# Two changes at the two ends of a decoder-trunk kernel: rows squared by ScalarE with low halves among the copies, and output rows turned feature by feature

## The edit

In the first stretch ScalarE squares each block of rows with an accumulated sum (one instruction a block), in place of GpSimd's square and two folds and VectorE's reduction. VectorE splits the first weight tile after the first copy of `xT`, and makes the low half of feature `k - 2` after the copy of feature `k`. In the last stretch the second half's root comes from ScalarE's logarithm and exponential with one step of refinement on VectorE, as in the other stages, and stands one place later in VectorE's order; TensorE turns the first 128 rows before it spreads that factor and the second 128 after it; the remaining rows and the sample are turned feature by feature as `xT` becomes ready, and the copies and stores are ordered to match.

```diff
--- before.py
+++ after.py
@@ -62,7 +62,9 @@
         ),
     ),
     "scalar": (
-        (),
+        (
+            "row_sums",
+        ),
         (
             "gate_exp", "gate_log", "b_tail_out",
         ),
@@ -85,7 +87,7 @@
     ),
     "gpsimd": (
         (
-            "ident_zero", "ones_ready", "ident_ready", "row_sums_ready",
+            "ident_zero", "ones_ready", "ident_ready", "row_sums_zero",
         ),
         (
             "ab_zeros",
@@ -338,10 +340,9 @@
         rows_s, _ = place("rows_sample", [NS, D_MODEL], F32, at=at_h + PT * D_MODEL * 4)
         gain_rows, _ = place("gain_rows", [DEPTH * 6 * KD, P], F32, at=at_h + (PT + 1) * D_MODEL * 4)
         at_row = at_h + (PT + 2) * D_MODEL * 4
-        row_squares, _ = place("row_squares", [P, 2, D_MODEL], F32, at=at_row)
-        row_parts, _ = place("row_parts", [P, PT + 1, 256], F32, at=at_row + 2 * D_MODEL * 4)
-        row_diag, _ = place("row_diag", [P, T], F32, at=at_row + 4 * D_MODEL * 4)
-        row_small, _ = place("row_small", [P, 3, 8], F32, at=at_row + 5 * D_MODEL * 4)
+        row_squares, _ = place("row_squares", [P, PT + 1, D_MODEL], F32, at=at_row)
+        row_diag, _ = place("row_diag", [P, T], F32, at=at_row + 5 * D_MODEL * 4)
+        row_small, _ = place("row_small", [P, 3, 8], F32, at=at_row + 6 * D_MODEL * 4)
 
         ps = stack.enter_context(nc.psum_tensor("ps", [P, 8, 512], F32))
 
@@ -811,7 +812,7 @@
         def act_y(e, g, y, s, pre):
             per, n_end = per_quad(g), g["first"] + 4 * (g["quads"] - 1)
             name = g["name"]
-            if g["kind"] == "down" and pre:
+            if g["kind"] == "down":
                 e.preload_act_table_set("natural_log_exp_and_others")
 
             def whole(i, j):
@@ -858,7 +859,8 @@
             tail(1)
             if pre:
                 act_pre(e, s + 1, 0, 2, 3)
-                act_y_root(e, s)
+            act_y_root(e, s)
+            if pre:
                 act_pre(e, s + 1, 0, 3, 5)
             act_split(e, n_end + 5, 0, nk_of(n_end + 5))
             if pre:
@@ -961,8 +963,7 @@
         def dve_first_diag(e):
 
             r_, tmp, mean = (row_small[:, x, 0:PT + 1] for x in range(3))
-            e.wait_ge(sem("gpsimd_stage"), nth["row_sums_ready"])
-            chain(e, e.tensor_reduce(mean, row_parts[:, :, :], AX.X, ALU.add))
+            e.wait_ge(sem("scalar_stage"), nth["row_sums"])
             chain(e, e.tensor_scalar(mean, mean, 1.0 / D_MODEL, EPS, ALU.mult, ALU.add))
             dve_rsqrt(e, r_, tmp, mean)
             e.tensor_tensor(row_diag[:, 0:SEQ].rearrange("p (c n) -> p c n", c=PT),
@@ -1066,8 +1067,9 @@
                         dve_y_mean(e, s)
                     if h == 0 and k == 3 and pre:
                         dve_y_root(e, s)
-                    if h == 0 and k == 5 and not pre:
-                        dve_rstd_y(e, s, 1)
+                    if h == 0 and k == KD - 2 and not pre:
+                        dve_y_mean(e, s)
+                        dve_y_root(e, s)
                     if h == 0 and k == 5 and pre:
                         dve_split(e, n_next + 1, 0, KD)
                 if h == 0:
@@ -3166,11 +3168,11 @@
             y_out = io["y_prompt"].rearrange("b (c p) d -> p (b c) d", p=P)
             e.wait_ge(sem("rows_out"), 4)
             e.dma_start(y_out[:, 0:2, :], rows_p[:, 0:2, :]).then_inc(sem("stored"), 16)
-            for c in (2, 3):
-                e.wait_ge(sem("rows_out"), c + 3)
-                e.wait_ge(sem("odd_rows_out"), c - 1)
-                e.dma_start(y_out[:, c, :], rows_p[:, c, :]).then_inc(sem("stored"), 16)
             e.wait_ge(sem("rows_out"), 7)
+            e.dma_start(y_out[:, 2, :], rows_p[:, 2, :]).then_inc(sem("stored"), 16)
+            e.wait_ge(sem("odd_rows_out"), 2)
+            e.dma_start(y_out[:, 3, :], rows_p[:, 3, :]).then_inc(sem("stored"), 16)
+            e.wait_ge(sem("rows_out"), 8)
             e.dma_start(io["y_sample"].rearrange("b t d -> (b t) d"), rows_s[:, :]).then_inc(sem("stored"), 16)
             e.wait_ge(sem("stored"), 16 * (4 + 6 * any(x[0] == "ab" for x in subs)))
             if ("ab", 0, 0) in subs:
@@ -3185,16 +3187,7 @@
             e.wait_ge(sem("gpsimd_stage"), nth["ident_zero"])
             e.affine_select(out=ident[:, :], in_=ident[:, :], compare_op=ALU.not_equal, fill=1.0, base=0,
                             pattern=[[-1, P]], channel_multiplier=1).then_inc(sem("gpsimd_stage"), reached("ident_ready"))
-            mark(e, "pool_small", e.memset(row_parts[:, PT, :], 0.0))
-            e.wait_ge(sem("rows_in"), 48)
-            for c in range(PT + 1):
-                n = P if c < PT else NS
-                rows_c = rows_p[:, c, :] if c < PT else rows_s[:, :]
-                sq = row_squares[0:n, c % 2, :]
-                mark(e, "pool_small", e.tensor_tensor(sq, rows_c, rows_c, ALU.mult))
-                mark(e, "pool_small", e.tensor_tensor(sq[:, 0:512], sq[:, 0:512], sq[:, 512:1024], ALU.add))
-                ins = e.tensor_tensor(row_parts[0:n, c, :], sq[:, 0:256], sq[:, 256:512], ALU.add)
-            ins.then_inc(sem("gpsimd_stage"), reached("row_sums_ready"))
+            e.memset(row_small[:, 2, PT:PT + 1], 0.0).then_inc(sem("gpsimd_stage"), reached("row_sums_zero"))
             for s, (kind, l, w) in enumerate(subs):
                 if kind == "ab":
                     pool_ab(e)
@@ -3225,28 +3218,48 @@
                     pe_ab(e, s)
                 if kind == "c":
                     pe_c(e, s)
-            pe_rows(e, len(subs) - 1, 1)
 
             ends = len(subs)
+
+            def rows_turned(c):
+                for q in range(2):
+                    for k in range(4):
+                        mm = e.transpose(ps[:, 2 * c + q, k * P:(k + 1) * P], xT[:, 4 * q + k, c * P:(c + 1) * P], ident[:, :])
+                    mm.then_inc(sem("rows_psum"), 1)
+
             e.wait_ge(sem("tail_out"), 2 * ends)
-            for c in range(PT):
-                e.wait_ge(sem("x_ready"), KD + 2 * KD * ends - (KD if c < 2 else 0))
-                for q in range(2):
-                    u = 2 * c + q
-                    if u >= 4:
-                        e.wait_ge(sem("rows_out"), u - 3)
-                    for k in range(4):
-                        mm = e.transpose(ps[:, u % 4, k * P:(k + 1) * P], xT[:, 4 * q + k, c * P:(c + 1) * P], ident[:, :])
+            e.wait_ge(sem("x_ready"), 2 * KD * ends)
+            rows_turned(0)
+            pe_rows(e, ends - 1, 1)
+            rows_turned(1)
+            e.wait_ge(sem("rows_out"), 4)
+            for k in range(KD):
+                e.wait_ge(sem("x_ready"), 2 * KD * ends + k + 1)
+                to = slice(k % 4 * P, (k % 4 + 1) * P)
+                for c in (2, 3):
+                    mm = e.transpose(ps[:, 2 * (c - 2) + k // 4, to], xT[:, k, c * P:(c + 1) * P], ident[:, :])
+                    if k == KD - 1:
+                        mm.then_inc(sem("rows_psum"), 1)
+                mm = e.transpose(ps[0:NS, 4 + k // 4, to], xT[:, k, SEQ:T], ident[:, :])
+                if k % 4 == 3:
                     mm.then_inc(sem("rows_psum"), 1)
-            for k in range(KD):
-                mm = e.transpose(ps[0:NS, 4 + k // 4, (k % 4) * P:(k % 4 + 1) * P], xT[:, k, SEQ:T], ident[:, :])
-            mm.then_inc(sem("rows_psum"), 1)
 
         @block.scalar
         def _(e):
+            def rows_squared(c):
+                n, rows_c = (P, rows_p[:, c, :]) if c < PT else (NS, rows_s[:, :])
+                return e.activation(row_squares[0:n, c, :], rows_c, ACT.Square, accum_out=row_small[0:n, 2, c:c + 1])
+
+            e.wait_ge(sem("rows_in"), 48)
+            rows_squared(0)
             act_split(e, 0, 0, KD)
+            rows_squared(1)
+            rows_squared(2)
             e.wait_ge(sem("vector_stage"), nth["gains_ready"])
             act_pre(e, 0, 0, 0, KD)
+            rows_squared(3)
+            e.wait_ge(sem("gpsimd_stage"), nth["row_sums_zero"])
+            rows_squared(PT).then_inc(sem("scalar_stage"), reached("row_sums"))
             act_split(e, 1, 0, KD)
             act_pre(e, 0, 1, 0, KD)
             for s, (kind, l, w) in enumerate(subs):
@@ -3257,11 +3270,16 @@
                     act_ab(e, s)
                 if kind == "c":
                     act_c(e, s)
-            for u in (0, 1, 2, 3, 4, 6):
+            for u in range(4):
                 e.wait_ge(sem("rows_psum"), u + 1)
-                e.copy(rows_p[:, u // 2, 4 * (u % 2) * P:4 * (u % 2 + 1) * P], ps[:, u % 4, :]).then_inc(sem("rows_out"), 1)
-            e.wait_ge(sem("rows_psum"), 2 * PT + 1)
-            e.copy(rows_s[:, :].rearrange("p (a n) -> p a n", a=2), ps[0:NS, 4:6, :]).then_inc(sem("rows_out"), 1)
+                e.copy(rows_p[:, u // 2, 4 * (u % 2) * P:4 * (u % 2 + 1) * P], ps[:, u, :]).then_inc(sem("rows_out"), 1)
+            e.wait_ge(sem("rows_psum"), 5)
+            e.copy(rows_p[:, 2, 0:4 * P], ps[:, 0, :]).then_inc(sem("rows_out"), 1)
```

(19 more changed lines are left out.)

## The program it belongs to

```python
def rmsnorm(x, g):
    xf = x.astype(jnp.float32)
    y = xf * lax.rsqrt(jnp.mean(xf * xf, axis=-1, keepdims=True) + NORM_EPS)
    return (y * g.astype(jnp.float32)).astype(x.dtype)

def swiglu(x, w_gate, w_up, w_down):
    return (jax.nn.silu(x @ w_gate) * (x @ w_up)) @ w_down

# run_trunk, both for the prompt (1 x 512 rows) and the sample (8 x 4 rows), D_MODEL = 1024, D_FF = 2816
    for layer in range(DEPTH):          # DEPTH = 2
        gains = norm_g[layer]
        hdn = rmsnorm(x, gains[0])
        x = x + 0.5 * rmsnorm(swiglu(hdn, ffn_w_gate[layer, 0], ffn_w_up[layer, 0], ffn_w_down[layer, 0]), gains[1])
        hdn = rmsnorm(x, gains[2])
        ...
        x = x + rmsnorm(mix, gains[3])
        hdn = rmsnorm(x, gains[4])
        x = x + 0.5 * rmsnorm(swiglu(hdn, ffn_w_gate[layer, 1], ffn_w_up[layer, 1], ffn_w_down[layer, 1]), gains[5])
```

## Where the time went without the edit

| quantity | value |
|---|---|
| median of three runs | 2719.87 us (2717.62 to 2722.52) |
| the profiled execution's own time | 2721.09 us |
| its span | 2719.2 us |
| TensorE matmuls busy | 2624.5 us, 97% of the span |
| VectorE busy | 1252.3 us, 46% |
| ScalarE busy | 873.1 us, 32% |
| GpSimd busy | 429.5 us, 16% |
| TensorE busy in 0 to 25.8 us | 10.56 us |
| TensorE busy in 25.8 to 47.0 us | 19.46 us |
| TensorE busy in 2698.2 to 2709.0 us | 5.75 us |
| TensorE busy in 2709.0 to 2719.2 us | 5.38 us |

### One profiled run, no edit

How to read it: one execution, slowest core, us unless ns; L and a number is a source line. 1 busy time by engine, 2 the same in 40 slices (tenths; PEclk the granted TensorE clock), 3 DMA queues, 4 the chain that set the end, 5 groups by cost and what they waited for, 6 DMA issues and landing times.

```text
span 2719.2 us, 51772 instructions
## 1 busy us (share of the span) xinstructions
PE 2624.5 (97%) x20485; PEld 2462.9 (91%) x20485; DVE 1252.3 (46%) x2012; ACT 873.1 (32%) x1531; POOL 429.5 (16%) x617
## 2 busy tenths in 40 slices
PE   7999999999888999999999999999999989999998
PEld 6999999977544899999999999989989979999998
DVE  6444325555544254442264442267646565444423
ACT  2222224133433242222242222243344444322221
POOL 3000003000343010000020000055335542000001
PEclk9999999999999899999999999999999989999998
DMA  3322322321899222233223233223310123323331
GB/s 114 90 85 85 106 80 71 79 72 58 286 340 327 74 77 85 85 99 92 74 70 91 87 94 97 74 60 85 85 37 1 32 71 109 93 85 92 98 88 42
DMA packets 397752, 262.99 MB, mean 97 GB/s; under 512 B 10984, under 2 KB 370613, under 8 KB 397608
## 3 DMA queue, kind: packets, MB, share of 16 engines
q1 hardware_dynamic: 386096, 223.03, 27.9%
q0 software_dynamic: 11536, 38.28, 4.2%
HBM read 251.71 MB, written 9.56 MB: 96 GB/s over the span
## 4 chain that ended last, share of the span: by engine, by line
PE 90%; DVE 5%; issue 1%; ACT 1%; POOL 1%; DMA 1%; SPq 0%; DVEq 0%; POOLq 0%; ACTq 0%
PE ps L496 68%; PE ps L482 5%; PE ps L2320 2%; PE ps L1433 1%; PE ps L2336 1%; PE ps L1445 1%; PE ps L1485 1%; PE ps L510 1%; PE ps L1376 1%; PE ps L1394 1%; PE ps L539 1%; PE ps L1377 1%; POOL xT L1027 1%; PE ps L2344 1%; DVE hd_lo L1001 1%
## 5 line engine op out<-in xcount | busy, mean ns | idle before, releaser
L474 DVE TENSOR_TENSOR w_lo<-w_raw,w_hi 128x1024 fp32r<-128x1024 f32 (+1 forms) x314 | 422.9, 1347 | 961.7 <-ACT w_hi L467 960.1
L496 PE MATMUL ps<-hd_hi,w_hi 128*128 128x272 f32 x3712 | 774.7, 290 | 4.5 <-DVE w_lo L474 4.3
L496 PE MATMUL ps<-hd_lo,w_hi 128*128 128x272 f32 x3712 | 767.7, 288 | 0.0
L496 PE MATMUL ps<-hd_hi,w_lo 128*128 128x272 f32 x3712 | 763.9, 287 | 0.0
L467 ACT CAST w_hi<-w_raw 128x1024 fp32r<-128x1024 f32 (+1 forms) x314 | 350.9, 1118 | 1104.6 <-PE ps L496 1029.9
L496 PEld LDWEIGHTS ps<-hd_hi,w_hi 128*128 128x128 f32 x3712 | 581.0, 189 | 13.4 <-issue 13.0
L496 PEld LDWEIGHTS ps<-hd_lo,w_hi 128*128 128x128 f32 x3712 | 584.5, 189 | 0.0
L496 PEld LDWEIGHTS ps<-hd_hi,w_lo 128*128 128x128 f32 x3712 | 582.0, 189 | 0.0
L1027 POOL TENSOR_TENSOR xT<-xT,rstd_rows 128x272 f32<-128x272 f32 x96 | 84.5, 909 | 1687.4 <-DVE rstd_rows L1052 1687.4
L496 PE MATMUL ps<-h_hi,w_hi 128*128 128x272 f32 x1232 | 255.3, 289 | 0.0
L496 PE MATMUL ps<-h_lo,w_hi 128*128 128x272 f32 x1232 | 254.6, 288 | 0.0
(11 more groups left out here) (522 smaller groups left out, 3078.7 us busy)
## 6 DMA issues: line engine op xcount, KB each, us to landing
w_raw<-in_ffn_w_gate_dram SPq DMA_DIRECT2D x88, 512.0 KB, 3.7
w_raw<-in_ffn_w_up_dram SPq DMA_DIRECT2D x88, 512.0 KB, 3.7
w_raw<-in_ffn_w_down_dram SPq DMA_DIRECT2D x64, 704.0 KB, 4.5
k_pages<-in_cache_a_k_dram SPq DMA_DIRECT2D x128, 256.0 KB, 4.5
v_pages<-in_cache_a_v_dram POOLq DMA_DIRECT2D x128, 256.0 KB, 4.6
w_raw<-in_c_w_in_dram SPq DMA_DIRECT2D x33, 512.0 KB, 4.0
w_raw<-in_ab_w_in_dram SPq DMA_DIRECT2D x25, 512.0 KB, 3.9
w_raw<-in_ab_w_out_dram SPq DMA_DIRECT2D x8, 512.0 KB, 3.5
```

The costliest lines, as they stand in the source:

```text
L474: e.tensor_tensor(w_lo[:, n % 2, 0:nk * P], raw[:, n % RAW, 0:nk * P], w_hi[:, n % 2, 0:nk * P].bitcast(F32), ALU.subtract).then_inc(sem(" ...
L496: mm = e.matmul(ps[:, bank + h, 0:TH], w, x[:, k0 + k, half(h)], start=first and k == 0 and w is wh and x is x_hi, stop=last and k == nk - ...
```

## Expected

The prediction took TensorE to set the time nearly everywhere, so only its waits at the two ends count. From 2719.9 us it took 7 us (first stretch) and 4 us (last stretch), giving 2708.9 us; predicted 2709 us, range 2704.5 to 2713.5 us.

## On the chip

New time over old: 0.9965, so close to no change.

The changed kernel takes 2708.90 us (median of 7 runs, 2705.91 to 2712.28), against 2718.18 us for the kernel before measured beside it (7 runs, 2714.16 to 2722.52). The ratio is 0.9965, with a 95% interval of 0.9954 to 0.9975: faster by 9.5 us, and by 6.8 to 12.5 us over the interval (2718.18 us times one minus the ratio and each bound; the two medians differ by 9.3 us). The profiled execution took 2705.91 us, with a span of 2704.3 us.

The account below looks back on a forecast made before the run.

Parts of the forecast that it names:

- the mechanism: Whole kernel: TensorE sets the time nearly everywhere, only its waits at the two ends count, and earlier starts stay gained.
- First stretch, 7 us forecast: Head of the kernel: with squaring off GpSimd, its 96 matmuls end sooner; gain 7 us, 5 to 8.5 possible.
- the first product near 22.5 us: Head: the last xT stands near 22.5 us and the first product starts there, with nothing left to wait for.
- 14 to 14.5 us for the 96 matmuls: Head: matmuls start near 22.5 us and end near 36.5 to 37 us instead of 44.6 us.
- the pacer of the copies of `xT`: Head: gains come about 1.8 us sooner, then VectorE's work on each later feature sets when the last xT stands.
- The forecast's own sum for VectorE: Head: each later feature costs VectorE a copy pair of about 0.86 us and a low half of 0.42 us.
- ScalarE's two late squarings: Head: about 1.1 us each, charged with up to half a microsecond through the second weight tile.
- Last stretch, 4 us forecast: End of the kernel: feature-by-feature turning shortens what follows the last xT; gain 4 us, 3 to 5 possible.
- The last xT comes a few tenths sooner at most: Last stretch: GpSimd's additions pace it and stay, so the last xT gains only a few tenths of a microsecond.
- The term for the turning: Last stretch, behind the last xT: three transposes (0.7 us) and two ScalarE copies (1.2 us) remain.
- what might bound the end: Last stretch: stores of both last row blocks begin within half a microsecond of each other and may bound the end.
- The way to a loss: Both ends: ScalarE paces, TensorE slows, stores pile up; 2718 us, or 2726 if head matmuls stay slow; slower 0.02.

## Afterwards

### Why the prediction was right, and where its terms were off

**The total.** 2709 us was forecast, as 11 us off 2719.9 us; 2708.90 us was measured, as 9.5 us (6.8 to 12.5) off 2718.18 us. That the two agree to 0.1 us is luck: by the medians the start was 1.7 us too high and the gain (11 against 9.3 us) 1.7 us too large. The marks in the traces give 12.6 us for the two ends, more than was forecast. The times can't tell 9.5 from 12 us, for a reason given under "the spread" below. What was right is the mechanism: only TensorE's waits at the two ends counted, and what it started earlier stayed gained, within the 2.9 us by which the middle differs between traces.

**The main cause.** GpSimd squared the input rows while VectorE made the first low halves, and VectorE's instructions with two SBUF inputs waited for GpSimd's in turn: eight low halves took 9.63 us instead of 3.38 us, and TensorE ran unbroken only from 31.5 us. With the squares moved to ScalarE and nothing else changed, the head of the first block ended at 37.4 us instead of 44.6 us (7.2 us of the 8.5). With the whole new first stretch it ended at 36.4 us, and with GpSimd put back to its old work beside that at 43.1 us: 6.7 us were lost again. So the contention is the cause, and the new order of the low halves is the smaller part (1.0 us without GpSimd's work; 1.5 us with it, in single traces whose heads differ by up to 1.1 us with the same first stretch). By the times, the first stretch changed alone took 8.5 us off (4.4 to 12.8), the last alone 5.6 us (2.7 to 8.7).

**First stretch, 7 us forecast, 8.5 us measured.** The forecast had the first product near 22.5 us (22.03 measured, just behind the last copy of `xT`) and the head's end at 36.5 to 37 us (36.1). Of the 8.5 us, 3.8 are the first product's earlier start (25.82 to 22.03 us); the other 4.7 are the head's own length, 18.8 us before and 14.1 after. Some 3 us of that are the gaps; the other 1.7 us, by an estimate from the traces, are TensorE's slow step at the start: 32 matmuls of the head stepped by 0.226 us before and 15 after, the rest by 0.125 us, and 17 times 0.10 us is 1.7 us. The forecast's 14 to 14.5 us for the 96 matmuls agrees with 14.1 us, but it gave no working for them, and the 13.10 us of the 84 before would make 15.0 us of 96. Two steps were off beneath that. The forecast made VectorE the pacer of the copies of `xT` and let the last one come sooner because the gains do. The gains did (12.1 instead of 14.0 us), but TensorE's transposes pace the copies at 1.29 us a feature (after the change, one begins at 18.53 and the next at 19.82 us; before, most features too), and the last copy came only 0.3 us sooner, at 21.9 instead of 22.2 us. The forecast's own sum for VectorE, 0.86 and 0.42 us a feature, was about as long, which hid the mistake; where VectorE had not to wait, copy, copy and low half took 1.10 us (15.01 to 16.11 us). And it charged up to 0.5 us for ScalarE's two late squarings: they cost 1.04 us each plus a readout of the sum of 0.18 us, but the second weight tile's low half was ready at about 26.8 us, and the gap in the matmuls was 0.1 us.

**Last stretch, 4 us forecast, 4.1 us measured, with its two terms off against each other.** "The last xT comes a few tenths sooner at most" failed: with the shorter root alone VectorE's first scaling of the last half, which starts the additions to `xT`, came 1.3 us sooner. Before, VectorE went through a chain of 12 small instructions and the factor's diagonal from 2699.37 to 2702.61 us (3.2 us); after, one small instruction, three on ScalarE and two on VectorE, with the diagonal behind them, take 1.9 us (2689.02 to 2690.87 us). This begins 1.8 us behind the last large matmul and not 1.35 us, as it stands one place later in VectorE's order, which gives back 0.4 us. The two matmuls that spread the factor over the partitions follow in 0.8 instead of 1.3 us, and that goes with the clock: before, TensorE had stood idle for 3.3 us ahead of them and the granted clock over them was 0.50 (its 1.2 GHz level); after, with the first transposes turned just ahead of them, it was 0.77 on average. The chain of waits of the kernel before:

```profile
2702.66 1.29 PE ps L561 x2
```

The term for the turning was 3.7 us by the same forecast (4 less the few tenths), and 2.7 us was measured. The transposes and copies came as expected; what gave back a microsecond was the stores, which the forecast named as what might bound the end. The last copy came 1.65 us after the last addition (2699.83 less 2698.18 us) instead of 6.5 us, but the tail behind it, up to the end of the span, grew from 2.4 to 4.5 us: both last row blocks, 512 KB each, and the sample's 128 KB are issued from 2699.39 to 2701.06 us, and the DMA engines then move 1.18 MB. By slices of 0.13 us of the kernel after, from 2699 us to the end of the span:

```profile
DMA  0000000007998999989999999999995930000000
GB/s 0 0 0 0 0 0 0 0 0 309 402 402 340 464 402 371 464 340 433 433 371 433 402 371 433 402 371 464 309 278 186 402 124 0 0 0 0 0 0 0
```

The digits are the busy share in tenths: the queues are full, near 400 GB/s, for most of 3 us (2700.2 to 2703.4 us), and the span ends 0.9 us behind that. Before, the first of the two blocks was on its way from 2713.17 us, while the second and the sample were still being turned. That an earlier or finer store would win it back wasn't tried.

**The way to a loss.** The forecast's way to 2718 or 2726 us was that ScalarE's squarings pace the head, that TensorE stays slow, and that the stores pile up at the end. The first two did not come about: TensorE's matmuls reached their short step (0.125 instead of 0.226 us from one to the next) at 25.5 us, against 36.4 us before, and ScalarE's squarings delayed the matmuls by 0.1 us. The third did, at 2.1 us (the tail's 4.5 less 2.4 us).

**The spread.** The seven times of the changed kernel go with the mean granted clock of their run: the four at 0.991 are 2705.91 to 2708.90 us, the three at 0.989 are 2709.20 to 2712.28 us. The middle of the kernel, whose program nobody changed, was 2650.5 to 2653.4 us long in the seven traces, and the longest was before's own, at 0.987. With the old first stretch it was 2653.4, 2652.9 and 2650.5 us, with the new one 2651.1, 2652.0, 2651.1 and 2651.5 us: no cost of the change is seen there. That the clock makes this spread is read from its going along with it, not tested.

### What to carry to other kernels

When one engine is busy 97% of the span, look at where it isn't: the first unbroken run of its matmuls and the chain behind its last one, and cut both traces there, since the spread of the middle (3 us here) hides changes of that size. A helper engine that is off every chain, as GpSimd was with its squares, can still cost 7 us of a kernel by standing in VectorE's way: compare the same instruction with and without it (3.38 against 9.63 us). And when work at the end is pulled together, sum the bytes that are then stored at once; they become the new end.

### What the runs showed of the hardware

- Instructions of VectorE that read their tensors from SBUF waited here for whole instructions of GpSimd, tiny ones too: two of the four 128x8 gain scalings took 1.22 and 1.14 us beside GpSimd's squares, each ending 0.04 us after GpSimd's instruction, and the other two 0.18 us each. VectorE's copies from PSUM into SBUF kept their 0.68 us.
- The first matmuls of the head step by 0.226 us and later ones by 0.125 us (the change comes at 36.4 us before and at 25.5 us after, in both cases behind the start of the first unbroken run of matmuls), while the rows give a granted clock of 1.00 for both stretches. At the start of these kernels the step tells more than the granted clock does.
- The clock came back while TensorE did only transposes (before the change too: 0.50 from 2702.6 us, and back at 1.00 by 2716.2 us). In a table of busy time by stretch of the kernel after (window; its length, PE busy, granted clock, DMA share, GB/s):

```profile
2694.10:2696.00 1.90, 1.85 (x9) 0.50 0.53 216
2696.00:2698.10 2.10, 2.10 (x12) 0.50 0.77 304
2698.10:2699.00 0.90, 0.86 (x7) 0.93 0.00 0
```

  With it a 128x128 transpose fell from 0.21 to 0.13 us and below. 0.50 and 1.00 are the 1.2 and 2.4 GHz levels.
